# Memory attention by token tiles, the norm's root in the exponential, and the norm weight row in three loads

## What was changed

- Memory scores are computed with the tokens on the partitions, one 128-token tile at a time (`sc`), in place of memory tokens on the partitions for all 512 tokens (`q`). The sum of the softmax comes from the exponential's `accum_out`, not from matmuls with ones, a logarithm and an exponential. Each tile is then multiplied by the reciprocals (`pn`), transposed on TensorE and copied by ScalarE (`pt`).
- The input of the memory step is transposed without its RMS root; the root is the `scale` of the exponential, and the 1/16 goes into the folded weights.
- The input of the MLP is multiplied by the root of the memory norm instead of its own. What is missing cancels in the post norm, whose epsilon is replaced by a computed one (`ff_eps`, `fe_col`). ScalarE still squares and sums that input; its Ln and Exp go.
- In `ob` the sum of the second half goes to Ln directly, with the first half's mean in the bias.
- `gbc` is loaded in columns 0 to 511, 512 to 767 and 768 to 1023, each with its own semaphore, and the first two parts of the mix row are issued ahead of the stores of `out`.
- Waits for the reuse of buffers are written out where the order alone kept them apart. The other units keep their place in `ORDER`, with the memory units put in by tiles.

```diff
+FF_EPS = (18, 21, 24, 27)
+GBC_PARTS = ((0, 512), (512, 768), (768, 1024))
...
-         "VnSffVSYffVSffVSfVnSffVSffVSffVSffVnSfffVSffVSffVSffVnPFFyFFyFYFFFFoFYoboFXoZoboTXZFboTXoFZbFTFXZFFTFqFqqFqFqqFddqqddFoFoobFoXoZFboTXZboFTXo"
-         "FZbFTXZFFTFrrrrffffffffffffffffffffffffffffffffPFFFFFFFFFFFFFFFFFFFFFFFFFFFFFrFFrFrr")
+         "fyfVSffYfVSfVnSffVSYffVSffVSfVnSffVSffVSffVSffVnSfffVSffVSffVSffVnPFFyFFyFYFFFFooFYobZFoXobZoXToFbZoXTqFbZFqFTXFFqFdFqTFqFDdFqqDdqoDFdFooDFb"
+         "ZoXFobZoXTobFZoXFTTFbZXFFTFrrrrffffffffffffffffffffffffffffffffPFFFFFFFFFFFFFFFFFFFFFFFFFFFFFrFFrFrr")
...
-    for hm in range(8):
-        beats.append((1.0, [("q", I, hm)] + ([("mn", I, hm // 2 - 1)] if hm in (2, 4, 6) else [])))
-    beats.append((0.6, [("mn", I, 3)]))
+    for t in range(4):
+        beats.append((1.0, [("sc", I, t, 0), ("sc", I, t, 1), ("pn", I, t), ("pt", I, t)]))
...
-            return gbc, d["gbc"], 16 * (3 * I + i + 1)
-        return (gbc, d["gbc"], 16 * (3 * I + 1)) if site == "ff" else (gbc_last, d["gbc_last"], 16 * (i + 1))
+            return gbc, 3 * I + i + 1
+        return (gbc, 3 * I + 1) if site == "ff" else (gbc_last, i + 1)
+
+    def row_loaded(eng, I, site, c0, c1):
+        row, cnt = gain_row(I, site)
+        for i, (p0, p1) in enumerate(GBC_PARTS):
+            if p0 < c1 and c0 < p1:
+                if row is gbc:
+                    eng.wait_ge(d[f"gbc{i}"], 16 * cnt)
+                else:
+                    eng.wait_ge(d["gbc_last"], 16 * cnt)
+        return row
...
-                    pe.wait_ge(s["dv_mo"], n["dv_mo", (I, k // 2)])
+                    pe.wait_ge(s["ac_mo"], n["ac_mo", (I, t)])
...
-        def q(u):
-            _, I, hm = u
-            wt = slab_buf(("q", I, hm // 4))
-            pe.wait_ge(*slab_sem(("q", I, hm // 4)))
-            pe.wait_ge(s["dv_tr"], n["dv_tr", ("mem", I, 3)])
+        def sc(u):
+            _, I, t, h = u
+            wt = slab_buf(("q", I, h))
+            pe.wait_ge(*slab_sem(("q", I, h)))
+            pe.wait_ge(s["dv_tr"], n["dv_tr", ("mem", I, t)])
             b = take_bank(u)
-            mm(b[:, :], [(wt[:, k, (hm % 4) * 128:(hm % 4) * 128 + 128], h2T[I][:, k, :]) for k in range(8)]).then_inc(s["pe_ms"], 1)
-
-        def mn(u):
-            _, I, hd = u
-            pe.wait_ge(s["ac_me"], n["ac_me", (I, 2 * hd + 1)])
-            b = take_bank(u)
-            mm(b[:, :], [(ones_bf, mem_pt(I, hd, mt)) for mt in range(2)]).then_inc(s["pe_mn"], 1)
+            mm(b[:, :], [(h2T[I][:, k, t * 128:(t + 1) * 128], wt[:, k, :]) for k in range(8)]).then_inc(s["pe_sc"], 1)
+
+        def ptr(u):
+            _, I, t = u
+            pe.wait_ge(s["dv_pn"], n["dv_pn", (I, t)])
+            b = take_bank(u)[:].bitcast(BF16).rearrange("p (c q) -> p c q", c=8)
+            inst = None
+            for k in range(8):
+                inst = eng.transpose(b[:, k, :], mem_p(I, t)[:, k * 128:(k + 1) * 128], ident_bf)
+            inst.then_inc(s["pe_pt"], 1)
...
         def xa(u):
             _, site, I, t = u
-            no = T["xn_no"][u[1:]]
-            if no >= 4:
-                before = [x for x in T["xn_no"] if T["xn_no"][x] == no - 2][0]
-                act.wait_ge(s["pe_tr"], n["pe_tr", before])
-            c, l, r = [xn_col(no, i) for i in range(3)]
-            chain(eng.activation(out=xnp(site, I, t), in_=src, func=AF.Square, accum_out=c))
+            c, l, r = [xn_col(u[1:], i) for i in range(3)]
+            if site in ("mem", "ff"):
+                if I and site == "mem":
+                    act.wait_ge(s["dv_fe"], n["dv_fe", (I - 1, t)])
+                junk_free()
+                inst = eng.activation(out=junk[:], in_=src, func=AF.Square, accum_out=c)
+                if site == "ff":
+                    inst.then_inc(s["ac_xr"], 1)
+                    junk_by[:] = [s["ac_xr"], n["ac_xr", u[1:]]]
+                    return
+                chain(inst)
+                junk_by[:] = [ac_own, own[0]]
+            else:
+                before = xn_before(u[1:])
+                if before is not None:
+                    act.wait_ge(s["pe_tr"], n["pe_tr", before])
+                chain(eng.activation(out=xnp(site, I, t), in_=src, func=AF.Square, accum_out=c))
...
         def ob(u):
             _, I, site, t = u
             act.wait_ge(s["dv_pa"], n["dv_pa", u[1:]])
-            chain(eng.activation(out=post_col(site, t, 3), in_=post_col(site, t, 2), func=AF.Ln, bias=EPS, scale=1.0 / D))
+            act.wait_ge(s["ac_ps"], n["ac_ps", u[1:] + (1,)])
+            chain(eng.activation(out=post_col(site, t, 3), in_=post_col(site, t, 1), func=AF.Ln, bias=post_col(site, t, 2), scale=1.0 / D))
             settle()
             eng.activation(out=post_col(site, t, 4), in_=post_col(site, t, 3), func=AF.Exp, scale=-0.5).then_inc(s["ac_pr"], 1)
 
-        def q(u):
-            _, I, hm = u
+        def sc(u):
+            _, I, t, h = u
             if I == 0:
-                act.wait_ge(*spilled(6 + hm // 4))
-            act.wait_ge(s["pe_ms"], n["pe_ms", u[1:]])
-            eng.activation(out=mem_pt(I, hm // 2, hm % 2), in_=bank_of(u)[:, :], func=AF.Exp, scale=1.0 / 16).then_inc(s["ac_me"], 1)
-
-        def mn(u):
-            take_tmp(act, u)
-            mrd = mem_rd(u)
-            act.wait_ge(s["pe_mn"], n["pe_mn", u[1:]])
-            eng.activation(out=mrd, in_=bank_of(u)[:, :], func=AF.Ln).then_inc(s["ac_ml"], 1)
-            act.wait_ge(s["ac_ml"], n["ac_ml", u[1:]])
-            eng.activation(out=mrd, in_=mrd, func=AF.Exp, scale=-1.0).then_inc(s["ac_mr"], 1)
+                act.wait_ge(*spilled(6 + t // 2))
+            act.wait_ge(s["ac_xr"], n["ac_xr", ("mem", I, t)])
+            act.wait_ge(s["pe_sc"], n["pe_sc", u[1:]])
+            inst = None
+            for e in range(2):
+                c0 = h * 512 + e * 256
+                inst = eng.activation(out=mem_p(I, t)[:, c0:c0 + 256], in_=bank_of(u)[:, e * 256:(e + 1) * 256], func=AF.Exp,
+                                      scale=xn_col(("mem", I, t), 2), accum_out=den_col(t, 2 * h + e))
+            inst.then_inc(s["ac_me"], 1)
+
+        def ptr(u):
+            _, I, t = u
+            act.wait_ge(s["pe_pt"], n["pe_pt", (I, t)])
+            eng.copy(out=oT[I][:, :, t * 128:(t + 1) * 128],
+                     in_=bank_of(u)[:].bitcast(BF16).rearrange("p (c q) -> p c q", c=8)).then_inc(s["ac_mo"], 1)
 
...
             _, I, t = u
             act.wait_ge(s["dv_fa"], n["dv_fa", u[1:]])
-            chain(eng.activation(out=ff_col(t, 5), in_=ff_col(t, 4), func=AF.Ln, bias=EPS, scale=1.0 / D))
+            act.wait_ge(s["dv_fe"], n["dv_fe", (I, t)])
+            chain(eng.activation(out=ff_col(t, 5), in_=ff_col(t, 4), func=AF.Ln, bias=fe_col(I, t), scale=1.0 / D))
             settle()
...
+    def store_free(eng, u):
+
+        _, J, name, c = u
+        if name == "fq" and J:
+            eng.wait_ge(s["pe_s"], n["pe_s", last_item(J - 1, "chk", c)])
+        elif name == "cq":
+            eng.wait_ge(s["pe_s"], n["pe_s", last_item(J, "fox", c)])
+        elif name == "ck" and J > 1:
+            eng.wait_ge(s["pe_s"], n["pe_s", last_item(J - 1, "chk", c, 4 * J - 5)])
+        elif name == "cv" and J > 1:
+            eng.wait_ge(s["pe_pv"], n["pe_pv", last_item(J - 1, "chk", 3, 4 * J - 8 + c)])
+        elif name == "fk" and J == 2:
+            eng.wait_ge(s["pe_pj"], max(n["pe_pj", ("vw", h, hm)] for h in range(2) for hm in range(8)))
+        elif name == "fv" and J == 2:
+            eng.wait_ge(s["pe_pj"], max(n["pe_pj", ("kw", hp, k)] for hp in range(2) for k in range(8)))
+        elif name == "fk" and J == 3:
+            eng.wait_ge(*spilled(5))
...
         def xb(u):
             _, site, I, t = u
-            no = T["xn_no"][u[1:]]
-            dve.wait_ge(s["ac_xr"], n["ac_xr", u[1:]])
-            eng.tensor_scalar(out=xnp(site, I, t), in0=norm_src(site, I, t), scalar1=xn_col(no, 2), scalar2=None,
+            if site in ("mem", "ff"):
+                dve.wait_ge(s["dv_po"], n["dv_po", (I, "mix" if site == "mem" else "mem", t)])
+                before = xn_before(u[1:])
+                if before is not None:
+                    dve.wait_ge(s["pe_tr"], n["pe_tr", before])
+                elif I == 0:
+                    dve.wait_ge(s["pe_pj"], max(n["pe_pj", (name, 7)] for name in ("kk", "vk")))
+                if site == "mem":
+                    eng.tensor_copy(out=xnp(site, I, t), in_=norm_src(site, I, t)).then_inc(s["dv_xn"], 1)
+                    return
+                dve.wait_ge(s["ac_xr"], n["ac_xr", ("mem", I, t)])
+                root = xn_col(("mem", I, t), 2)
+            else:
+                dve.wait_ge(s["ac_xr"], n["ac_xr", u[1:]])
+                root = xn_col(u[1:], 2)
+            eng.tensor_scalar(out=xnp(site, I, t), in0=norm_src(site, I, t), scalar1=root, scalar2=None,
                               op0=ALU.mult).then_inc(s["dv_xn"], 1)
...
         def op(u):
             _, I, site, t, h = u
```

(153 more changed lines are left out.)

41 lines of the change are left out of this document (24 added, 17 removed).

## The program it belongs to

```python
def rmsnorm(x, g):
    return x * rsqrt(mean(x * x, axis=-1) + EPS) * g

h = rmsnorm(x, g_mix_pre); proj = h @ w_in           # fox q,k,v, gate, chunk q,k,v
y_fox = forgetting_attention(...)                    # 8 heads of 64, causal, decay bias
y_chk = chunked_relpos_attention(...)                # 8 heads of 64, own chunk + 8 before
y = concat([rmsnorm(y_fox, g_fox_out), rmsnorm(y_chk, g_chk_out)])
x = x + rmsnorm(y @ w_out, g_mix_post)
h = rmsnorm(x, g_mem_pre); mem_n = rmsnorm(mem, g_mem_kv)   # 256 memory tokens
q, k, v = h @ w_mq, mem_n @ w_mk, mem_n @ w_mv              # 4 heads of 256
p = softmax(q @ k.T / 16)
x = x + rmsnorm((p @ v) @ w_mo, g_mem_post)
h = rmsnorm(x, g_ff_pre)
x = x + rmsnorm(square(relu(h @ w_ff1)) @ w_ff2, g_ff_post)
```

## Baseline

| | |
|---|---|
| median of 3 executions | 1106.59 us (1101.54, 1106.59, 1108.14) |
| profiled execution, span of its slowest core | 1100.4 us (cores 1091.8 to 1100.4) |
| TensorE matmul busy | 1001.7 us (91%) |
| ScalarE busy | 593.8 us (54%) |
| VectorE busy | 538.0 us (49%) |
| GpSimd busy | 94.4 us (9%) |
| chain that ended last | PE 72%, ACT 10%, issue 6%, DVE 5%, DMA 5% |
| mean granted TensorE clock of that core | 0.980 |

### One profiled run, no edit

One profiled execution on the slowest core, in us unless ns is written; L12 is line 12 of the kernel. 1 busy time (PEld: TensorE's weight loads), 2 busy tenths in 40 slices (PEclk: granted clock), 3 DMA queues, 4 the chain that ended last, 5 costly groups with the idle time before them and its releaser, 6 DMA issues.

```text
span 1100.4 us, 23410 instructions; the slowest of 8 cores (1091.8 to 1100.4 us)
## 1 busy us (share of the span) xinstructions
PE 1001.7 (91%) x7682; PEld 599.3 (54%) x7776; DVE 538.0 (49%) x1216; ACT 593.8 (54%) x1442; POOL 94.4 (9%) x133
## 2 busy tenths in 40 slices
PE   4898888897999999898799999889889999999996
PEld 2344554444546776344455587544444577564685
DVE  3356646557764113537775311454666543475213
ACT  3345357687763454567676355666866633544211
POOL 2000010011000011000001001000100101010000
PEclk9999999998999999999899999999989999999998
DMA  9995997797987978783887677856487798989931
GB/s 156 193 179 95 199 157 128 230 157 123 147 123 115 151 115 155 235 177 52 151 138 120 114 138 107 188 192 136 66 187 119 132 197 204 153 119 202 171 66 77
DMA packets 91044, 161.24 MB, mean 147 GB/s; under 512 B 7600, under 2 KB 74416, under 8 KB 84656
## 3 DMA queue, kind: packets, MB, share of 16 engines
q0 software_dynamic: 79504, 121.66, 69.1%
q1 hardware_dynamic: 10992, 37.75, 10.6%
q10 hardware_dynamic: 432, 0.32, 0.1%
HBM read 252.01 MB, written 12.58 MB: 240 GB/s over the span
## 4 chain that ended last, share of the span: by engine, by line
PE 72%; ACT 10%; issue 6%; DVE 5%; DMA 5%; ACTq 0%; POOL 0%; DVEq 0%; SPq 0%; POOLq 0%
PE bank L676 47%; PE bank L870 19%; PE bank L804 4%; ACT pt L965 3%; DMA wsl<-w_in 2%; ACT arena L907 2%; DMA gbc<-g_mix_post 1%; PE bank L686 1%; ACT yn L974 1%; DMA folded_k<-arena 1%; ACT junk L985 1%; DVE xres L1278 1%; DMA arena<-x 1%; ACT arena L965 1%; ACT f32p L1019 1%
## 5 line engine op out<-in xcount | busy, mean ns | idle before, releaser
L676 PE MATMUL bank<-actT,wsl 128*128 128x512 bf16 x1551 | 360.1, 383 | 15.6 <-DMA wsl<-w_in 3.1
L676 PEld LDWEIGHTS bank<-actT,wsl 128*128 128x128 bf16 x1600 | 152.1, 99 | 198.3 <-issue 33.4
L965 ACT ACTIVATE pt<-bank,biasI 128x512 bf16<-128x512 f32 (+3 forms) x288 | 158.9, 635 | 68.5 <-PE bank L676 68.2
L870 PE MATMUL bank<-wsl,arena 128*128 128x256 bf16 x1600 | 182.7, 273 | 0.0
L676 PE MATMUL bank<-wsl,actT 128*128 128x512 bf16 x736 | 174.2, 384 | 8.9 <-DVE arena L1264 2.7
L870 PEld LDWEIGHTS bank<-wsl,arena 128*128 128x128 bf16 x1600 | 153.8, 98 | 31.3 <-issue 11.5
L676 PEld LDWEIGHTS bank<-wsl,actT 128*128 128x128 bf16 x768 | 72.7, 99 | 96.1 <-issue 20.7
L1019 ACT ACTIVATE f32p<-bank 128x512 f32<-128x512 f32 x128 | 76.6, 600 | 89.8 <-PE bank L676 87.2
L1295 DVE TENSOR_TENSOR arena<-f32p 128x512 bf16<-128x512 f32 x128 | 87.9, 691 | 72.7 <-ACT f32p L1019 71.8
L965 ACT ACTIVATE pt<-bank,small 128x128 bf16<-128x128 f32 (+3 forms) x192 | 85.3, 530 | 10.3 <-PE bank L676 8.6
L1361 POOL DMA_DIRECT2D wsl<-w_ff x54 | 39.9, 740 | 419.0 <-PE bank L676 339.1
(11 more groups left out here) (152 smaller groups left out, 1064.2 us busy)
## 6 DMA issues: line engine op xcount, KB each, us to landing
wsl<-w_ff POOLq DMA_DIRECT2D x54, 1024.0 KB, 11.1
wsl<-w_in POOLq DMA_DIRECT2D x16, 1024.0 KB, 11.3
arena<-x SPq DMA_DIRECT2D x16, 512.0 KB, 7.8
wsl<-w_out POOLq DMA_DIRECT2D x8, 1024.0 KB, 11.6
wsl<-folded_k POOLq DMA_DIRECT2D x8, 1024.0 KB, 7.5
wsl<-folded_v POOLq DMA_DIRECT2D x8, 1024.0 KB, 7.4
xres<-x SPq DMA_DIRECT2D x12, 512.0 KB, 9.5
out<-xres SPq DMA_DIRECT2D x12, 512.0 KB, 5.8
```

Of the source, the lines that this page charges most:

```text
L676: inst = eng.matmul(out, lhsT=l, rhs=r, start=(first and i == 0), stop=(last and i == len(pairs) - 1))
L870: inst = eng.matmul(b[:, c0:c0 + 256], lhsT=arena[:, kg * 16 + i, t * 128:(t + 1) * 128], rhs=wt[:, i, :], start=(opens and i == 0), stop= ...
L965: eng.activation(out=pt_of(u)[:, n0:n1], in_=bank_of(u)[:, n0:n1], func=AF.Exp, bias=bias, scale=1.0).then_inc(s["ac_ex"], 1)
```

## Timing with the edit

Run time went up by 2.1%.

The change made the kernel slower: 1127.73 us (median of 4, 1124.27 to 1128.06) against 1104.3 us before (median of 4, 1101.54 to 1108.14), a ratio of 1.021 with a 95% interval of 1.0189 to 1.023. The profiled execution's span is 1122.5 us.

What follows compares the result with a forecast made beforehand. TensorE was taken to bound the kernel, with its idle time in the block fronts to be won: 1106.6 - 8 (row loads) - 6 (shorter path) + 0.3 (TensorE's work) = 1093 us, 8 times in 10 between 1077 and 1106.

Steps and rivals of the forecast that it cites:

- The three row loads win 8 us: Fronts of two blocks: VectorE's 15.4 us wait for the mix row goes; of TensorE's 14.3 us idle, 8 are won.
- The shorter path to the transposes wins 2 us in each of three blocks: First three blocks, residual to transposes and scores to output projection: less waiting and drain, 2 us each, 6 in all.
- Nothing is to be had in the last block: Front of the last block, filled with the previous block's MLP product: TensorE idles only 0.9 of 69 us, no gain.
- TensorE's own work stays even: All four blocks: eight 512-column matmuls fewer each, 6.9 us in all, against 32 more transposes each, 7.2 us.
- The added waits are for events already passed: Waits added by the change: the order has already passed their events; no term in the sum.
- Square, 1.16 us for two: Path from residual to transposes: the copy no longer waits for Square, put at 1.16 us for two, nor Ln and Exp.
- Idle time of 7.3, 8.9 and 7.0 us in three windows bounds the gain: Fronts of second and third block: TensorE idles 7.3 of 50, 8.9 of 50 and 7.0 of 50 us, the time winnable.
- The strongest way to the other side: Memory step with nothing woven between: each of 16 tiles' chains stalls TensorE 1.73 us, 28 us less 14 won, 1120 us.

## Looking back

### Why the prediction was wrong

The forecast was 1093 us, a gain of 14 us from idle time in the fronts of the blocks; the change took 1127.73 us against 1104.3 before, 2.1% more. The step that failed is one that the sum did not have: the prediction took the order of the units around the memory step as given and put no price on it, and this order cost some 25 us. Of the two gains in the sum, the 8 us for the row loads came to 1.3 us, and the 6 us for the shorter path show in the traces only when the old order is kept.

**Main cause: the order of the units.** The memory step by tiles came with a new order for scores, residual adds, copies, squares, transposes, some output projections and the products that fold v into w_mo. With the old order alone put back, and all else of the change kept, the kernel took 1099.99 us, a ratio of 0.9983 to before in place of 1.0210: some 25 us of the 1104 belong to the order. Two single stalls are isolated, and neither was in the forecast. (A front, below, is the time from a block's first output tile to its first squared ReLU, mean of the eight cores.)

- In block 0 the first tile's scores came up before the spill of the folded weights had landed in HBM, whose buffers their exponentials overwrite. ScalarE waited for it, 1.8 to 10.1 us by core, and the roots of the output tiles stood behind that in its order. With other buffers for the first two tiles the kernel took 1117.67 us, a ratio of 1.0142 in place of 1.0210.
- In block 1 the slab of w_in, loaded in order of first use, fell behind that of the folded keys and into the stores. On the slowest core the stores took 12.4 us to land, the reload of the residual started late, VectorE waited 7.9 us and TensorE 8.3. With the two slabs swapped back the kernel took 1117.24 us, a ratio of 1.0135.

Without both it took 1113.37 us, a ratio of 1.0099. What is left against the old order, 1.2%, lies in the fronts of block 0 (107.3 us against 99.4), block 1 (93.9 against 92.1) and block 2 (91.1 against 86.7), less what the new order wins in block 3. Its causes stay open. One part can be read in block 2, where two exponentials of memory scores, a square and a 1024-column copy stand ahead of the attention's exponentials on ScalarE (start, duration):

```profile
791.01 0.54 ACT L1039 ACTIVATE arena<-bank,stat 128x256 bf16<-128x256 f32 x1
...
791.93 0.65 ACT L1013 ACTIVATE junk<-bank 128x512 bf16<-128x512 f32 x1
...
792.52 1.05 ACT L1046 COPY actT<-bank 128x1024 bf16<-128x1024 bf16 x1
793.41 2.48 ACT L993 ACTIVATE pt<-bank,biasI 128x512 bf16<-128x512 f32 x4
```

```profile
794.30 0.28 PE L817 MATMUL bank<-fv,pt 128*128 128x65 bf16 x4 [1.00 <-ACT pt L993]
```

TensorE's waits for the attention's exponentials sum to 7.5 us over the whole span of the change's slowest core, and to 3.6 us in the old order:

```profile
PE bank L817 <- ACT pt L993: 7.5, 16, 1.8
```

```profile
PE bank L817 <- ACT pt L993: 3.6, 11, 0.7
```

In the front of block 2 they are 1.9 us against none on the mean core, of the 4.4 us by which this front is longer. That is a reading of the trace; it was not isolated by a run.

**The clock made the stalls dearer.** The mean core had 62.8 us at the lower clock after and 40.6 before, and 42.5 in the old order. A microsecond at half rate costs at most half of one in which TensorE has work, so up to 11 of the 20 us that the mean core lost are the clock after stalls, not the stalls. The Trainium skill ("TensorE: Matmul & The Clock Gate", Terms) has the same reckoning: where the clock lets K of every N pulses pass, the penalty is about the throttled time × (1 − K/N). The trace agrees in kind: eight matmuls took 3.60 us after a gap of 5.75 us and 1.89 us ahead of it.

**Step by step.**

- *The three row loads win 8 us.* Wrong in size. The row in three loads, put alone into the kernel before, took 1100.67 us, a ratio of 0.9988 with an interval of 0.9972 to 1.0004: 1.3 us of the 8, and the interval does not shut out zero. The 15.4 us wait, half of it ahead of block 1 and half ahead of block 2, did go. But ahead of block 1 the reload of the residual ends in the same stretch and was hidden behind the row: VectorE then waited for that, 1.7 to 6.2 us on each of the eight cores, and the front of block 1 became no shorter (94.2 us for 92.5). Ahead of block 2 no wait took its place, and the front of block 2 became 2.6 us shorter.
- *The shorter path to the transposes wins 2 us in each of three blocks.* About right in size where the order is the old one. Against the kernel with the three row loads alone, the change in the old order has fronts that are 2.4, 2.1 and 2.1 us shorter in blocks 0, 1 and 2 (99.4, 92.1 and 86.7 us for 101.8, 94.2 and 88.8), 6.6 us against the 6 forecast. These are single profiled executions, and the two kernels differ in all of the new memory step, not in the path alone. What is won there is lost in block 3 (next point). And the border of a norm site keeps its gap: TensorE's wait for the last tile's multiplication in block 1 was 5.45 us before and 6.20 after:

```profile
530.15 1.01 PE L686 MATMUL bank<-cbf,arena 128*128 128x128 bf16 x8 [5.45 <-DVE arena L1116]
```

```profile
551.22 1.01 PE L699 MATMUL bank<-cbf,arena 128*128 128x128 bf16 x8 [6.20 <-DVE arena L1207]
```

- *Nothing is to be had in the last block.* Right against the kernel before, 114.3 us for 115.2. But the new bodies in the old order lose 4.2 us there (119.4), 3.1 of them one wait, so the new order is needed in that block. With the old order in three blocks and the new in the last the kernel took 1094.3 us, a ratio of 0.9922. That is the forecast time within 1.3 us, but by the ratio 8.6 us were won where 14 were forecast, as the forecast started from 1106.6 us.
- *TensorE's own work stays even.* It holds: on the six cores whose records are complete TensorE was busy for 1012.6 us in the old order and 1011.8 before, with 41 us at the lower clock in both; the forecast had 0.3 us more.
- *The added waits are for events already passed.* This holds in the old order, where with every one of them in place the loss was gone. It was not asked of a wait that both kernels have, that of the memory exponentials for the spill: the new order brought it ahead of its event, for up to 10.1 us.
- *Square, 1.16 us for two.* A misreading that no term uses: the row is one tile's square with the reading of its sum (1.06 and 0.19 us), and not two squares.
- *Idle time of 7.3, 8.9 and 7.0 us in three windows bounds the gain.* Nearly sound there: in these windows of the kernel before 284, 287 and 320 matmuls stand beside 287, 289 and 324 weight loads, so some nine matmul records are missing, about 2 us of the 23.2 at 0.22 us each. Over the whole span the idle time of this core reads too high: it has 7682 matmuls for 7776 weight loads and 98.7 us idle, where a core with all its records and nearly the same span, 1100.1 us, has 87.6.
- *The strongest way to the other side: each tile's chain stalls TensorE where nothing is woven between, 1120 us.* That the sign and the size came near is luck, as the mechanism did not occur where it was expected. In the last block, where no attention is woven in, the slowest core had 0.2 us of idle time in 114; the stalls came in blocks 0 and 1, from a spill and a reload.

### What to carry to other kernels

When units move in a hand-made order, follow what the move drags along: which loads are issued in order of first use and what they now collide with, which buffers the earlier unit overwrites and who still reads them, and what stands behind it on an engine that works in that order. Before a wait is counted as won, ask which transfer ends next in the same stretch, here the residual's reload behind the row. Judge an order by stage: here the new one was right in the block without attention and wrong in the three with it, and taking each where it wins gave 0.8% below the kernel before.

### What the runs showed of the hardware that was not expected

A weight load of 1 MB in the software queue took 16.9 to 20.4 us to land on the eight cores when it ran beside stores and reloads, against a median of 11.3 us for such loads on the slowest core of the kernel before. The last three stores ahead of block 1 took 10.2 us on the mean core beside it, and 6.5 us with this load issued some 13 us earlier. It is not the whole of it: in the kernel before these stores took 4.2 us, and with nothing but the row in three loads they took 9.9 us, the weight load as early as before. What made them slow there no run separates.

On the slowest core of the change, from 452 to 472 us, the software queue held 45.2% of the engines' time with 1.05 MB in 1039 packets, the hardware queue 51.3% with 3.53 MB in 1068. The Trainium skill ("DMA: Bandwidth & Descriptors", Queues, rings and completion order) says that each engine goes round the queues for which it has work and drains a whole packet, some 9 to 17 descriptors, before it switches. By that, a queue of small pieces takes as many turns as one of large pieces. The nearly equal counts would fit this if the profile's packets are bundled alike in both queues, which no row here shows, and no run separates it from other causes of slow loads.
